# Cache pages fetched in a hardware loop, four to a turn, instead of in unrolled code

## What was changed

Register loads and DMAs now run in a loop of `PAGES // 4` = 4 turns. A turn loads four page numbers and then issues four DMAs; the index in the page table and the destination in SBUF are computed from the loop's counter. The early loads of `first_places` in the block before are gone: each `cmp_pages` waits for the page table and then loads its own. All batches of both caches go through the new helper, on SyncE, GpSimd and ScalarE.

```diff
-        def page_places(eng, cache, first):
-            return [eng.value_load(page_row[0:1, first + q:first + q + 1], min_val=0, max_val=cache.shape[0] - 1)
-                    for q in range(PAGES)]
-
-        def load_pages(eng, cache, places, into, event, part=slice(0, 256)):
-            for q, place in enumerate(places):
-                eng.dma_start(into(q), cache[bass.ds(place, 1)].rearrange("a p n -> (a p) n")[:, part])\
-                   .then_inc(sem(event), 16)
-
-        first_places = {}
...
-                sp.wait_ge(sem("page_table_in"), 16)
-                first_places[0] = page_places(sp, a["cache_cmp"], 0)
...
-                pool.wait_ge(sem("page_table_in"), 16)
-                first_places[1] = page_places(pool, a["cache_cmp"], PAGES)
...
+        def load_pages(eng, cache, first, b, event, part=slice(0, 256), spare=None):
+            into, step, base = (pages_flat, 256, b * PAGES * 256 + part.start) if spare is None else (spare, 128, 0)
+            with eng.Fori(0, PAGES // 4) as s:
+                places = [eng.value_load(page_row[0:1, bass.ds(s * 4 + (first + q), 1)],
+                                         min_val=0, max_val=cache.shape[0] - 1) for q in range(4)]
+                for q, place in enumerate(places):
+                    eng.dma_start(into[:, bass.ds(s * (4 * step) + (base + q * step), part.stop - part.start)],
+                                  cache[bass.ds(place, 1)].rearrange("a p n -> (a p) n")[:, part])\
+                       .then_inc(sem(f"{event}{b}"), 16)
+
         def cmp_pages(eng, q, odd):
             if q == 0:
-                places = first_places[odd]
-            else:
-                places = page_places(eng, a["cache_cmp"], (2 * q + odd) * PAGES)
+                eng.wait_ge(sem("page_table_in"), 16)
             if q == 1:
                 eng.wait_ge(sem("conv_turned"), TILES)
             if q >= 2:
                 eng.wait_ge(sem("compressed"), 2 * (q - 1))
-            b = 2 * (q % 2) + odd
-            load_pages(eng, a["cache_cmp"], places, lambda k: pages[:, PAGES * b + k, :], f"cmp_page{b}")
+            load_pages(eng, a["cache_cmp"], (2 * q + odd) * PAGES, 2 * (q % 2) + odd, "cmp_page")
...
-        def last_pages(eng, event, part, batches, places=None):
+        def last_pages(eng, event, part, batches):
             for b in batches:
-                places = places or page_places(eng, a["cache_sel"], HALF + b * PAGES)
-                load_pages(eng, a["cache_sel"], places, lambda q: pages[:, PAGES * b + q, part], f"{event}{b}", part)
-                places = None
+                load_pages(eng, a["cache_sel"], HALF + b * PAGES, b, event, part)
```

More of the change, by code:

```diff
@@ L654, in cmp_pages @@
                 eng.wait_ge(sem("compressed"), 2 * (q - 1))
-            b = 2 * (q % 2) + odd
-            load_pages(eng, a["cache_cmp"], places, lambda k: pages[:, PAGES * b + k, :], f"cmp_page{b}")
+            load_pages(eng, a["cache_cmp"], (2 * q + odd) * PAGES, 2 * (q % 2) + odd, "cmp_page")
         def cmp_bank(q, v):
             return 4 if (q, v) == (3, 1) else 4 + q
+        pages_flat = flat(A1, 18688)
         with nc.Block() as block:
@@ L899, in _ @@
                 for b in range(4):
-                    load_pages(sp, a["cache_sel"], page_places(sp, a["cache_sel"], b * PAGES),
-                               lambda q, b=b: pages[:, PAGES * b + q, :], f"sel_page{b}")
+                    load_pages(sp, a["cache_sel"], b * PAGES, b, "sel_page")
             @block.tensor
@@ L1030, in _ @@
             def _(pool):
-                load_pages(pool, a["cache_sel"], page_places(pool, a["cache_sel"], HALF + 3 * PAGES),
-                           lambda q: last_values[:, P * q:P * q + P], "sel_values3", slice(P, 2 * P))
+                load_pages(pool, a["cache_sel"], HALF + 3 * PAGES, 3, "sel_values", slice(P, 2 * P), last_values)
             @block.scalar
```

## The program it belongs to

```python
past_cmp = cache_cmp[page_table].reshape(db, past, N_KV, 2, HEAD_DIM)
k_p, v_p = compress_blocks(past_cmp, *cmp_w)          # blocks of 64 -> one key, one value
o_cmp, imp = compressed_attention(q, k_c, v_c, pos)
idx, valid = select_blocks(imp, pos)
rows, vrows = block_rows(idx, valid)
r_past = jnp.minimum(rows, past - 1)
phys = page_table[bi, r_past // PAGE_SIZE]
kv_past = cache_sel[phys, r_past % PAGE_SIZE, gi]
o_sel = selected_attention(q, kv_g, vrows, sel_kv, own_mask)
```

## Baseline

| what | before |
|---|---|
| median time | 1754.07 us |
| profiled execution: its time, its span | 1747.69 us, 1745.8 us |
| TensorE busy (matmuls) | 1424.1 us, 82% |
| VectorE, ScalarE, GpSimd busy | 664.2, 372.0, 194.1 us |
| DMA, 380 to 420 us | 243 GB/s |
| DMA over the whole span | 195 GB/s |
| instructions | 22199 |

### Its profile

How to read it: one execution, slowest core, us unless ns; L and a number is a source line. 1 busy time by engine, 2 the same in 40 slices (tenths; PEclk the granted TensorE clock), 3 DMA queues, 4 the chain that set the end, 5 groups by cost and what they waited for, 6 DMA issues and landing times. The chain is left out here.

```text
span 1745.8 us, 22199 instructions
## 1 busy us (share of the span) xinstructions
PE 1424.1 (82%) x7464; PEld 829.9 (48%) x7464; DVE 664.2 (38%) x1309; ACT 372.0 (21%) x794; POOL 194.1 (11%) x347
## 2 busy tenths in 40 slices
PE   6999998569889778824599932999999999999950
PEld 4665454159655555612355512445444544454420
DVE  3597666541487666645122263001000110010007
ACT  4000111031356554521011100111111111111103
POOL 0000011172100000023000000011111111111111
PEclk9999999789599999966799965999999999999985
DMA  7500000095430000045311105999999999999927
GB/s 263 228 1 6 13 15 19 15 318 178 122 97 2 1 1 2 1 139 146 148 72 48 52 5 197 372 407 397 410 407 405 404 413 410 401 403 408 403 109 283
DMA packets 83031, 337.08 MB, mean 193 GB/s; under 512 B 9834, under 2 KB 45803, under 8 KB 64834
## 3 DMA queue, kind: packets, MB, share of 16 engines
q1 hardware_dynamic: 65130, 287.76, 42.4%
q0 software_dynamic: 15440, 47.30, 7.8%
q10 hardware_dynamic: 2384, 1.06, 0.2%
HBM read 311.20 MB, written 29.45 MB: 195 GB/s over the span
## 5 line engine op out<-in xcount | busy, mean ns | idle before, releaser
L1763 PE MATMUL ps<-arena 128*128 128x512 f32 x544 | 240.9, 599 | 0.0
L1763 PEld LDWEIGHTS ps<-arena 128*128 128x128 f32 x544 | 102.4, 191 | 137.6 <-issue 137.4
L366 PE MATMUL ps<-arena 128*128 128x512 f32 (+3 forms) x432 | 158.9, 527 | 0.0
L519 DVE SCALAR_TENSOR_TENSOR arena<-arena 128x1024 f32<-128x1024 f32 x120 | 147.7, 1282 | 1.3
L1464 PE MATMUL ps<-arena 128*128 128x512 f32 (+1 forms) x288 | 128.6, 600 | 15.9 <-DVE arena L1559 15.9
L1817 PE MATMUL ps<-arena 128*128 128x512 f32 x272 | 120.1, 593 | 6.1 <-DMA arena<-scratch_h,ints 6.1
L1771 PE MATMUL ps<-arena 128*64 128x256 f32 x1088 | 121.2, 380 | 0.0
L321 PE MATMUL ps<-arena 128*128 128x352 f32 x384 | 117.0, 466 | 3.6 <-issue 3.1
L1062 ACT ACTIVATE arena<-ps,arena 128x640 f32<-128x640 f32 (+7 forms) x128 | 90.0, 703 | 118.7 <-DVE arena L1141 104.7
L366 PEld LDWEIGHTS ps<-arena 128*128 128x128 f32 (+1 forms) x432 | 77.2, 180 | 79.3 <-issue 72.0
L972 PE MATMUL ps<-arena 128*128 128x128 f32 x528 | 82.2, 285 | 35.8 <-ACT arena L1072 32.1
(11 more groups left out here) (355 smaller groups left out, 1568.4 us busy)
## 6 DMA issues: line engine op xcount, KB each, us to landing
arena<-in_w_gate SPq DMA_DIRECT2D x34, 2048.0 KB, 11.6
arena<-in_w_up SPq DMA_DIRECT2D x34, 2048.0 KB, 16.4
arena<-in_w_down SPq DMA_DIRECT2D x34, 2048.0 KB, 16.6
arena<-in_x_prompt SPq DMA_DIRECT2D x16, 512.0 KB, 6.5
arena<-in_cache_cmp SPq DMA_DIRECT2D x64, 128.0 KB, 5.6
arena<-in_cache_cmp POOLq DMA_DIRECT2D x64, 128.0 KB, 5.5
arena<-in_cache_sel SPq DMA_DIRECT2D x64, 128.0 KB, 2.3
arena<-scratch_y SPq DMA_DIRECT2D x16, 512.0 KB, 5.6
```

What stands on the lines that cost most here:

```text
L366: mm = pe.matmul(ps[:n, b + o // 512, 0:w], xT[:, k, t * P:t * P + n], w_tm[:, k, o:o + w], start=(k == 0), stop=(k == KT_ - 1))
L519: ins = dve.scalar_tensor_tensor(o, i, dw[:, c, j:j + 1], o, ALU.mult, ALU.add)
L1763: mm = pe.matmul(ps[:, bank, :], xgT_l[:, k, :], w[LARGE][:, k, :], start=(k == 0), stop=(k == KT_ - 1))
```

## On the chip

Change in run time: +0.81%.

The changed kernel takes 1764.71 us (median of 20 runs, 1756.57 to 1769.64) against 1749.63 us (20 runs, 1746.28 to 1760.06) for the kernel before: a ratio of 1.0081, 95% interval 1.0069 to 1.0092. It is slower by 14 us, 12 to 16.

The account below looks back on a forecast made before the run. The prediction took cache pages, not TensorE, to set the pace in the compression and the sample attention. From 1754 us it added 5 for the compression and 3 for the sample attention: 1762 us, range 1749 to 1777.

Parts of the forecast that it names:

- the barrier opens up to 9 us earlier, and the loads come back behind it: Before and in the compression: sixteen first loads move behind the barrier, over four turns; first pages perhaps 2 us sooner.
- what is lost in the compression is the loads done ahead: Compression on POOL: loads formerly hidden now show; POOL ends about 421 us plus loop cost, was 416.35; 5 us taken.
- the pages set the pace in the whole stage: Compression: cache pages, not TensorE, set the pace; TensorE waits 14.44 us for the first pages.
- part of the loop's arithmetic hides behind the request in flight: Compression on POOL: about 0.2 us a page would make its end 434 us, but a part hides behind POOL's request.
- The estimate of 0.2 us a page: Compression's page loop on POOL: destination arithmetic and branches cost about 0.2 us a page.
- the sample attention loses 3 us: Sample attention: loads and requests already in series; eight loop turns add about 3 us where TensorE waits.
- The way to the other side: Whole kernel: turns nearly free, loads behind requests in flight, earlier barrier keeps some 6 us: 1748 us; no separate chance given.

## Looking back

### Why the prediction was right or wrong

The forecast was 8 us slower, in a range from 5 us under to 23 us over; measured were 14 us (12 to 16). The direction and the places were right: the time is lost where TensorE waits for pages. The two sizes were too small (5 us taken in the compression of the past, 10.6 measured; 3 us in the sample attention, 5.1 measured), and the reason given for the larger one was wrong. That the forecast of 1762 us lies near the measured 1764.71 owes something to the three first runs of before, whose median was 1754.07; with 20 runs it is 1749.63.

**The main cause.** The loop makes every page dearer for the queue that asks for it. On POOL four pages take 5.34 us in the loop and 4.54 us written out in the same order: about 0.5 us is the arithmetic that turns the loop's counter into table index and SBUF address, 0.3 us is the turn (two turns of eight pages take 10.39 us each, which tells the two apart). POOL and SyncE ask for 64 pages each in series in the compression, and for 32 pages each ahead of the scores of streams 4 to 7, and in both stretches TensorE waits for the last of them: 33.1 us where it was 14.4, and 16.3 where it was 10.9. With the loop written out, and the order of loads and DMAs, the missing early loads and the earlier barrier left as changed, the kernel took 1746.27 us, a ratio of 0.9992 to before (0.9974 to 1.0009). This shows that the loop's code is the whole loss, within the 3 us or so of that interval.

**That the barrier opens up to 9 us earlier, and the loads come back behind it: right.** It opened 9.5 us earlier (349.10 to 339.60 us on TensorE), as POOL's sixteen loads had held it. With this move alone in the kernel before, the time was 1746.70 us, a ratio of 0.9997 (0.9982 to 1.0012): no gain and no loss. The first product with pages was forecast perhaps 2 us sooner; it came 3.3 us sooner in that kernel, and 1.4 us later in the changed one. There POOL's first sixteen requests, the last that TensorE waits for, end at 361.77 us, against 359.21 with the move alone: 2.6 of the 4.7 us between the two. The other 2.1 us lie between the request's end and TensorE's start (8.7 us against 6.5), and no run says why.

**That what is lost in the compression is the loads done ahead: wrong.** The prediction counted the loads that had hidden behind the additions and behind the wait for TensorE, let POOL end at 421 us plus the loop's cost instead of 416.35, and took 5 us for the stage. Without the loop but in the new order POOL did end at 422.25 us, and TensorE reached the last quarter at 425.26 us (before: 424.13) with no wait for pages; the block ended 1.2 us later than before. The step that failed is the one from POOL's end to TensorE's start. TensorE needs both queues' pages, and before the change SyncE ended last, at 420.42 us, while TensorE was busy with the batches ahead until 423.27. Of the 5.9 us that POOL ends later, 4.1 only bring it level with SyncE; the later of the two ends moved by 1.8 us (420.42 to 422.25). That the pages set the pace in the whole stage was wrong too: once the first had come, TensorE's gaps were 2.65 and 0.85 us, and its own work set the pace.

**That part of the loop's arithmetic hides behind the request in flight: wrong as to where, and too much was taken off for it.** The estimate of 0.2 us a page was what the trace shows (1.34 against 1.135), and 434 us for POOL's end was close to the measured 431.37. But between two turns POOL stood idle for 2.9 us, where the unrolled order left 2.25: nothing hid behind the request. What hid did so behind POOL's additions: the two turns that follow them, eight requests from 394.35 us, have no idle time between them. So POOL ends 9.1 us later than with the loop written out, and not the 64 x 0.2 = 12.8 us of all turns. This term, and not the loads ahead, makes the stage end 10.6 us later, twice the 5 that were taken. Of those, 8.0 us lie between the unrolled kernel's start of the last quarter and the changed one's (425.26 to 433.25 us); another 1.4 us are the first 64 products behind the wait, which took 8.84 us instead of 7.42. After the 2.34 us in which TensorE stood idle for these pages, its granted clock was 0.50 from 433.25 to 436.00 us, the lower level of 1.2 GHz; with the loop written out it was 1.00, 2.4 GHz, over the same products. The remaining 1.2 us are those of the new order without the loop.

**That the sample attention loses 3 us: right in mechanism, mis-sized.** There loads and DMAs were in series before, and TensorE waits for the end of both queues, so all of the loop's cost shows. The term was eight turns at about 0.4 us; left out was the arithmetic of 32 pages, though the prediction's own 0.2 us a page gives 6.4 us here. The wait grew from 10.9 to 16.3 us, and the stage from 96.0 to 101.1. The two parts by the rates of POOL, 32 x 0.13 + 8 x 0.29, give 6.5 us, a little over the 5.1 measured here and close to the 6.6 by which the stage grew with the loop in it alone. In that kernel the wait was 17.85 us and the time 10 us over before (6.5 to 13.5). With the loop everywhere but in this stage the time was 14 us over (9.6 to 18.7); why the two come to more than the 14 us of the whole change stays open.

**The way to the other side: not taken.** It needed turns that cost almost nothing and loads done behind the request in flight. A turn costs about 0.3 us, and its loads are in series with the requests.

### What to carry to other kernels

A queue that issues small DMAs in series is a pipeline stage with a time of its own: add up its register loads, its address arithmetic and its requests for each transfer, and compare the sum with what the consumer takes; here 0.2 us more for a page, on queues of 64 and 32 pages that TensorE waits for, made 14 us. Before a lost overlap is charged, look for slack between the queue's last request and the consumer's start, and for a second queue that ends later still: here POOL could end 5.9 us later for 1.2 us at the end of the stage. Work moved from in front of a barrier to behind it, on the engine that opens it last, was here neither gain nor loss.

### What the hardware showed that was not expected

A register load of one page number is as dear for the queue as the request: on POOL's queue about 285 ns for the read, 147 ns for arithmetic and 18 ns for the bounds, 0.57 us from one to the next with the gaps between. Fixed addresses are cheaper by a step that can be counted in the trace (42 steps for 24 loads against one for each, and 66 against 37 ns at each DMA).

The prompt attention, which on TensorE holds the same instructions in every kernel, took different times, in step with the clock granted 30 to 70 us after its start. The stretch in the kernel before, and then in the kernel with the loop in the sample attention alone, which differs from before only in later stages (columns: stretch, length, busy time of PE, PEld, DVE, ACT, POOL with counts, granted clock, DMA share, GB/s):

```profile
472.04:512.04 40.00, 35.22 (x235) 20.18 (x232) 31.73 (x103) 22.10 (x91) 0.00 (x0) 0.80 0.47 139
```

```profile
472.27:512.27 40.00, 36.84 (x209) 20.85 (x209) 29.84 (x98) 20.42 (x85) 0.00 (x0) 0.66 0.42 127
```

Over the seven traces the clock in these 40 us went 0.83, 0.83, 0.80, 0.79, 0.73, 0.68, 0.66, and the prompt attention took 301.0, 301.3, 301.6, 301.4, 303.8, 304.7, 305.7 us. Just after the block's start the clock falls to the lower level, 1.2 GHz. Before the fall TensorE had been busy for 10.9 of the 12.0 us up to the block's start, at 1.00. In the kernel before the clock stands at 0.50 from 444 to 488 us, in the changed one from 454 to 504 us, and then at 2.4 GHz; TensorE was busy for all of the last 2 us at the lower level in both. In the two kernels with 0.83 it also rose for a few us in between (to 1.00 from 473 to 475 us with the loop written out). The 2.2 us that this block seems to lose to the change are of this kind, and the loop need not be their cause: with two turns of eight pages, also a loop, the block took 301.3 us, and the longest time, 305.7 us, belongs to a kernel whose program is that of before up to the block's end. The stretch behind the sample attention, which no edit touches, varied as well: 906.2 us before, 902.0 with the loop written out, 910.6 with the loop in the sample attention alone. Why the clock comes back later in some executions no run here shows.
